# The last stage of a PEER layer: first u tiles split one stage earlier, last rows gathered into free buffers, tile-by-tile final scaling

### Which function is being tuned?

```python
# T = 512 tokens, D = 1024, 8 heads x 16 picks per token, 16384 experts (128 tiles of 128)
def peer_ffn(h, w_query, sub_keys, u, v):
    ...                       # product keys give eidx (T, 128) and gate (T, 128)
    def block(args):
        xt, it, gt = args
        ue = u[it]
        ve = v[it]
        a = jax.nn.gelu(jnp.einsum('nd,ned->ne', xt, ue), approximate=False)
        return jnp.einsum('ne,ned->nd', a * gt, ve)
    ...
x = x + peer_ffn(h2, peer_w_query[layer], peer_sub_keys[layer], peer_u[layer], peer_v[layer])
return rmsnorm(x, final_norm_g)
```

### What does the change do?

The stage ahead (`build_gates`) now also splits u tiles 0 and 1 of the last stage: ScalarE copies the high parts after its second and third last Gelu, each on a semaphore of its own load, and VectorE forms the remainders. The last stage leaves these four operations out, and its semaphore counts shift by two. The rows of the last quad (63) are gathered into the four `u_raw` buffers once the last u tile is split, ahead of those of quad 62; the gathers of a quad signal one semaphore instead of four. At the end VectorE scales token tile 0 before it adds the gathered sums (tile 1), and no longer waits for all additions before the first scaling.

```diff
--- before.py
+++ after.py
@@ -1409,7 +1409,7 @@
         u_hi2, u_lo2 = keep["u_hi2"], keep["u_lo2"]
         keep["picked"] = nc.dram_tensor("picked", [P, 3, GATHERED], F32).ap()
         keep["later"] = ExitStack()
-        keep["u_again"] = keep["later"].enter_context(nc.semaphore("u_again_in"))
+        keep["u_again"] = [keep["later"].enter_context(nc.semaphore(f"u_again_in{i}")) for i in range(USLOTS)]
         hot_j = sb("hot_j", [P, 2, BATCH, P])
         hot_i = sb("hot_i", [P, 2, BATCH, P])
         chunk = sb("chunk", [P, 2, P, CHUNK])
@@ -1463,7 +1463,7 @@
             for e in range(USLOTS):
 
                 sp.wait_ge(s_ulo, TILES - USLOTS - AHEAD + e + 1)
-                sp.dma_start(u_raw[:, e, :, :], dram["peer_u"][e]).then_inc(keep["u_again"], 16)
+                sp.dma_start(u_raw[:, e, :, :], dram["peer_u"][e]).then_inc(keep["u_again"][e], 16)
                 store(TURNS - 1, e)
             sp.wait_ge(s_picked, 16)
             for s in s_st:
@@ -1502,6 +1502,10 @@
                 for e in range(USLOTS):
                     rest_u(it * USLOTS + e + AHEAD, (e + AHEAD) % USLOTS)
             rest_u(TILES - 1, USLOTS - 1)
+            for e in range(2):
+
+                dve.wait_ge(s_uhi, TILES - AHEAD + e + 1)
+                dve.tensor_tensor(u_lo_of(e), u_raw[:, e, :, :], u_hi_of(e).bitcast(F32), ALU.subtract).then_inc(s_ulo, 1)
 
         @block.tensor
         def _(pe):
@@ -1578,6 +1582,10 @@
                 gelu(TURNS - 1, e)
                 if e == 0:
                     split_ahead(TURNS - 1, e)
+                if e in (1, 2):
+
+                    act.wait_ge(keep["u_again"][e - 1], 16)
+                    act.copy(u_hi_of(e - 1), u_raw[:, e - 1, :, :]).then_inc(s_uhi, 1)
     keep["carry"].close()
 
 
@@ -1634,7 +1642,8 @@
         s_u = [sem(f"u5_in{i}") for i in range(E)]
         s_v = [sem(f"v_in{i}") for i in range(E)]
         s_g = [sem(f"g_in{i}") for i in range(2)]
-        s_rows = [sem(f"rows_in{i}") for i in range(VG)]
+        s_rows = [sem(f"rows_in{z}") for z in range(PER + 1)]
+        last_rows = u_raw[:].rearrange("p s k j -> p s (k j)")
         s_uhi, s_ulo, s_act, s_gel = sem("u5_hi_r"), sem("u5_lo_r"), sem("act5_pe"), sem("gel5_r")
         s_vhi, s_vlo, s_wgt, s_whi, s_wlo = sem("v_hi_r"), sem("v_lo_r"), sem("wgt_r"), sem("w_hi_r"), sem("w_lo_r")
         s_out, s_quad = sem("out_pe"), sem("quad_pe")
@@ -1690,7 +1699,7 @@
                 for e in range(E):
                     if inside(kind, e, 4):
                         n, s, _ = tile_of(it, e, 4)
-                        sp.wait_ge(s_ulo, it * E + e + 1)
+                        wait(sp, s_ulo, it * E + e - 1)
                         sp.dma_start(u_raw[:, s, :, :], dram["peer_u"][bass.ds(n, 1), :, :, :]
                                      .rearrange("a p k j -> p (a k) j")).then_inc(s_u[s], 16)
                     if inside(kind, e, 3):
@@ -1732,13 +1741,20 @@
                                                 bass.IndirectOffsetOnAxis(ap=spot_i[:, t:t + 1], axis=0)).then_inc(s_spot, 16)
 
             def gather_rows(r):
-                for q in range(r * PER, (r + 1) * PER):
+                if r == ROUNDS - 1:
+
+                    pool.wait_ge(s_ulo, NKEYS - 2)
+                    for j in range(4):
+                        t = token(QUADS - 1, j)
+                        pool.indirect_dma_start(last_rows[:, j, :], None, values,
+                                                bass.IndirectOffsetOnAxis(ap=row_i[:, t:t + 1], axis=0)).then_inc(s_rows[PER], 16)
+                for q in range(r * PER, min((r + 1) * PER, QUADS - 1)):
                     for j in range(4):
                         t, slot = token(q, j), (q % PER) * 4 + j
                         if q >= PER:
                             pool.wait_ge(s_quad, q - PER + 1)
                         pool.indirect_dma_start(rows[:, slot, :], None, values,
-                                                bass.IndirectOffsetOnAxis(ap=row_i[:, t:t + 1], axis=0)).then_inc(s_rows[slot], 16)
+                                                bass.IndirectOffsetOnAxis(ap=row_i[:, t:t + 1], axis=0)).then_inc(s_rows[q % PER], 16)
 
             pool.wait_ge(s_index, 3)
             gather_spots(0)
@@ -1750,7 +1766,10 @@
         @block.scalar
         def _(act):
             def split_u(n, s, turn):
-                wait(act, s_u[s], 16 * turn)
+                if isinstance(turn, int) and turn == 0:
+                    act.wait_ge(s_again[s], 16)
+                else:
+                    act.wait_ge(s_u[s], 16 * turn)
                 wait(act, s_act, n - 1)
                 act.copy(u_hi[:, s % 2, :, :], u_raw[:, s, :, :]).then_inc(s_uhi, 1)
 
@@ -1779,9 +1798,6 @@
                         gelu(n, s)
                         split_w(n, s)
 
-            act.wait_ge(s_again, 16 * E)
-            split_u(0, 0, 0)
-            split_u(1, 1, 0)
             split_v(0, 0, 0)
             gelu(0, 0)
             split_w(0, 0)
@@ -1798,7 +1814,7 @@
         def _(dve):
             def rest_u(n, s):
                 wait(dve, s_act, n - 1)
-                dve.wait_ge(s_uhi, n + 1)
+                dve.wait_ge(s_uhi, n - 1)
                 dve.tensor_tensor(u_lo[:, s % 2, :, :], u_raw[:, s, :, :], u_hi[:, s % 2, :, :].bitcast(F32),
                                   ALU.subtract).then_inc(s_ulo, 1)
 
@@ -1872,8 +1888,6 @@
             dve.tensor_copy(spot_i[:, 0:P], flat[:, 1, 0:P]).then_inc(s_index, 1)
             dve.tensor_scalar(spot_i[:, P:2 * P], flat[:, 1, P:2 * P], float(P), None, ALU.add).then_inc(s_index, 1)
 
-            rest_u(0, 0)
-            rest_u(1, 1)
             rest_v(0, 0)
             weigh(0, 0, 0)
             rest_w(0, 0)
@@ -1885,15 +1899,15 @@
             dve.wait_ge(s_out, NKEYS)
             for m in range(SPOTS):
                 accumulate(2 + m // 2, m % 2, m)
-            dve.wait_ge(s_quad, QUADS)
-            for half in range(2):
-                accumulate(1, half, SUMS + half)
             dve.wait_ge(s_fg, 16)
             for i, t in enumerate(ORDER):
+                if i == 1:
+                    dve.wait_ge(s_quad, QUADS)
+                    for half in range(2):
+                        accumulate(1, half, SUMS + half)
                 dve.wait_ge(s_std, i + 1)
                 dve.reciprocal(rstd[:, i:i + 1], std[:, i:i + 1]).then_inc(s_rstd, 1)
                 dve.wait_ge(s_rstd, i + 2)
-                dve.wait_ge(s_acc, 2 * NT)
                 for half in range(2):
                     c = slice(half * BANK, (half + 1) * BANK)
                     dve.scalar_tensor_tensor(x_sb[:, t, c], x_sb[:, t, c], rstd[:, i:i + 1], fgain[:, c],
@@ -1902,7 +1916,7 @@
         @block.tensor
         def _(pe):
             def activations(n, s):
-                pe.wait_ge(s_ulo, n + 1)
+                wait(pe, s_ulo, n - 1)
                 wait(pe, s_gel, n - 1)
                 for k in range(KD):
                     for a, b in ((u_hi, h2hi), (u_hi, h2lo), (u_lo, h2hi)):
@@ -1928,12 +1942,12 @@
                 pe.wait_ge(s_window, q + 1)
                 if kind == "open" and z == 0 and half_of(it, kind):
                     pe.wait_ge(s_acc, 2)
-                for j in range(4):
-                    pe.wait_ge(s_rows[z * 4 + j], it * 16)
+                final = kind == "tail" and z == PER - 1
+                pe.wait_ge(s_rows[PER if final else z], 16 * 4 if final else it * (16 * 4))
                 for half in range(2):
                     c = slice(half * BANK, (half + 1) * BANK)
                     for j in range(4):
-                        last = pe.matmul(psum[j * COLS:(j + 1) * COLS, SUMS + half, :], window[:, z, j, :], rows[:, z * 4 + j, c],
+                        last = pe.matmul(psum[j * COLS:(j + 1) * COLS, SUMS + half, :], window[:, z, j, :], last_rows[:, j, c] if final else rows[:, z * 4 + j, c],
                                          start=(kind == "open" and z == 0), stop=(kind in ("close", "tail") and z == PER - 1))
                 last.then_inc(s_quad, 1)
```

### Where does the old version spend its time?

The page is one execution under the profiler, slowest core; times in us unless marked ns, Lnnn a source line. Parts: engine busy times, 40 slices in busy tenths (PEclk is TensorE's granted clock), DMA queues, the critical chain, the costliest instruction groups (busy, mean ns, idle before and its releaser), DMA issues. The chain is left out here.

```text
span 1916.0 us, 32083 instructions
## 1 busy us (share of the span) xinstructions
PE 1762.7 (92%) x11464; PEld 1456.3 (76%) x11464; DVE 1109.7 (58%) x2245; ACT 780.1 (41%) x1268; POOL 954.5 (50%) x743
## 2 busy tenths in 40 slices
PE   7979857979999996888998999999999999999996
PEld 5867724449998896888997877778787777878774
DVE  3662678236679999885444545554555545455453
ACT  5333326333333343434443444444444444444442
POOL 3473621006577792000003767666676666766662
PEclk9989969889999997889998999999999999999998
DMA  5211150015444463466777999999999999999995
GB/s 179 99 53 58 18 183 25 1 58 176 158 157 157 124 190 108 160 242 218 228 229 255 328 342 327 335 343 330 329 330 341 338 327 334 326 344 330 333 320 181
DMA packets 166004, 427.22 MB, mean 223 GB/s; under 512 B 23456, under 2 KB 74400, under 8 KB 165280
## 3 DMA queue, kind: packets, MB, share of 16 engines
q1 hardware_dynamic: 118992, 273.20, 43.2%
q0 software_dynamic: 45056, 134.38, 19.0%
q10 hardware_dynamic: 1872, 18.56, 2.4%
HBM read 390.02 MB, written 36.04 MB: 222 GB/s over the span
## 5 line engine op out<-in xcount | busy, mean ns | idle before, releaser
L1740 POOL DMA_INDIRECT rows<-in_peer_v,row_i x256 | 281.8, 1101 | 198.3 <-PE psum L1936 129.9
L1731 POOL DMA_INDIRECT spot<-acts_first,spot_i x256 | 300.5, 1174 | 83.0 <-issue 77.4
L1909 PE MATMUL psum<-h2hi,u_hi 128*128 128x256 f32 x1024 | 294.2, 287 | 8.6 <-DVE u_lo L1802 8.6
L1909 PE MATMUL psum<-h2lo,u_hi 128*128 128x256 f32 x1024 | 291.1, 284 | 0.0
L1909 PE MATMUL psum<-h2hi,u_lo 128*128 128x256 f32 x1024 | 290.4, 284 | 0.0
L1909 PEld LDWEIGHTS psum<-h2hi,u_hi 128*128 128x128 f32 x1024 | 195.9, 191 | 63.0 <-DVE u_lo L1802 31.5
L1919 PE MATMUL psum<-v_hi,w_lo 128*128 128x512 f32 x512 | 202.7, 396 | 0.0
L1919 PE MATMUL psum<-v_lo,w_hi 128*128 128x512 f32 x512 | 202.1, 395 | 0.0
L1919 PE MATMUL psum<-v_hi,w_hi 128*128 128x512 f32 x512 | 201.9, 394 | 0.0
L1802 DVE TENSOR_TENSOR u_lo<-u_raw,u_hi 128x1024 fp32r<-128x1024 f32 x128 | 157.5, 1231 | 71.3 <-ACT u_hi L1755 71.3
L1813 DVE TENSOR_TENSOR wgt<-gel,g_in 128x256 f32<-128x256 f32 x128 | 55.4, 433 | 246.8 <-ACT gel L1765 246.8
(11 more groups left out here) (242 smaller groups left out, 4069.3 us busy)
## 6 DMA issues: line engine op xcount, KB each, us to landing
u_raw<-in_peer_u SPq DMA_DIRECT2D x256, 512.0 KB, 4.2
v_raw<-in_peer_v SPq DMA_DIRECT2D x128, 512.0 KB, 6.6
acts_first<-gel SPq DMA_DIRECT2D x128, 128.0 KB, 2.0
gates<-chunk ACTq DMA_DIRECT2D x4, 4096.0 KB, 12.3
g_in<-gates SPq DMA_DIRECT2D x64, 256.0 KB, 2.9
wring<-in_w_in SPq DMA_DIRECT2D x24, 512.0 KB, 3.6
wq_raw<-in_w_query SPq DMA_DIRECT2D x16, 512.0 KB, 5.7
w_out<-in_w_out SPq DMA_DIRECT2D x1, 4096.0 KB, 18.7
```

The lines of the kernel that those rows point to most:

```text
L1731: pool.indirect_dma_start(spot[:, t:t + 1], None, spots, bass.IndirectOffsetOnAxis(ap=spot_i[:, t:t + 1], axis=0)).then_inc(s_spot, 16)
L1740: pool.indirect_dma_start(rows[:, slot, :], None, values, bass.IndirectOffsetOnAxis(ap=row_i[:, t:t + 1], axis=0)).then_inc(s_rows[slot], 16)
L1909: last = pe.matmul(psum[:, ACTS + s % 2, 0:DENSE], a[:, s % 2, k, :], b[:, k, GATHERED:T], start=(k == 0 and a is u_hi and b is h2hi), sto ...
```

### How long did it take before?

| | us |
|---|---|
| median of 3 runs | 1917.18 (1903.87 to 1917.84) |
| the profiled execution's own time | 1917.83 |
| its span | 1916.0 |
| TensorE matmul busy in the span | 1762.7 (92%) |
| VectorE busy | 1109.7 (58%) |
| ScalarE busy | 780.1 (41%) |
| GpSimd busy | 954.5 (50%) |

### What did the forecast say?

The prediction took TensorE to pace the last stage except at its two ends. Start 5 us and end 10.5 us (sum 15.5), plus 2 us for fewer waits, led from 1917.2 to 1900 us, range 1886 to 1906.

### What happened to the run time?

The kernel needs nearly the same time, 0.45% less.

Over 22 runs each, the changed kernel takes 1906.33 us (median; 1892.66 to 1911.33) and the kernel before 1914.97 us (1900.64 to 1919.77): ratio 0.9955, 95% interval 0.9935 to 0.9975, so 0.25% to 0.65% faster. The gain of 8.64 us is about half of the 17 us forecast, and the time lies just above the range.

A forecast was written before the change was run, and what follows sets the result against it.

The forecast's parts named there:

- The work at the stage's start: Start of last stage: splitting two u tiles one stage earlier brings first gate product to about 1037, 5 us gained.
- The work at the stage's end: End of last stage: early gathers and earlier scaling end the last scaling at about 1902.5 instead of 1913.0, 10.5 us gained.
- Fewer waits on semaphores: Inside the rounds: three waits fewer before each of 62 quads give 0 to 4 us more, taken as 2 us.
- The way to slower that was named: Both stage ends: joint u loads, ScalarE work holding the preceding stage, early gathers delaying quad 62; 1922 us, slower 0.03.

### Why the gain was half of the forecast

The main cause: two chains meet at the first group of four gathered tokens (quad 0), and the change shortened only one. TensorE reached that quad 4.6 us earlier, but the quad's rows are brought by GpSimd's gathers, whose chain starts with the last stage's block and lost no operation. The rows came 45.35 us after the block's start in the changed kernel and 46.45 us in the kernel before, where TensorE had already waited 0.89 us for them. With the rows of the first two quads gathered ahead of the second round's activations ("spots"), the changed kernel's stage took 869.25 us in place of 875.61; the same reordering of the unchanged kernel brought 1.0 us.

- **The work at the stage's start (forecast: 5 us gained; measured: 0.5 us lost).** This is the step that failed. The prediction held that TensorE sets the pace of the whole stage but for its two ends, so that splitting two u tiles one stage earlier would shorten it by the 5 us by which the first gate product came earlier. The first half held: the product came 6.62 us after the block's start in place of 11.78. The failed half is that the 5 us were put into the sum without asking which wait ends last further on. The trace of the kernel before showed it: from the block's start to quad 0 the chain of waits ran through GpSimd's gathers and not through TensorE, and TensorE waited 0.89 us for the rows there, its only pause of over 0.3 us between its first matmuls of the stage and the last rounds. The wait is small, but it means that TensorE already came ahead of the rows; the slack of the gathers was nil. With the split alone the kernel took 1916.43 us against 1913.12 us for the kernel before (ratio 1.0008, interval 0.9979 to 1.0037).
- **Idle time cost more than itself.** Behind the wait of 4.40 us the granted clock went to half, and the quad's matmuls took 3.08 us in place of 1.92. With the slow matmuls behind them that ate the 1.10 us by which the rows came earlier, and 0.5 us more. With the split alone the wait was 7.45 us, the quad took 3.64 us, and the stage came out 3.3 us longer than before.
- **The work at the stage's end (forecast: 10.5 us; measured: 10.57 us in the trace).** Every part held: GpSimd had the room for four early gathers, the last quad's matmuls ran behind those of the two quads before, and one token tile's scaling moved ahead of the last additions. The last scaling ended 11.90 us after the first of these three quads began, and the prediction's sum has 12.0. With this part alone the kernel was faster by the same ratio as with the whole change, 0.9955.
- **Fewer waits on semaphores (forecast: 2 us; measured: nothing).** No row stood behind this term. The 59 steps from the second quad to the sixty-first took 789.8 us in both kernels (1090.17 to 1879.98 before, 1077.73 to 1867.55 after).
- **The way to slower that was named** (loads issued together, the longer end of the preceding stage, the early gathers in the way of the quad before) did not occur. With the rows of the first quads earlier, the start gave 5.8 us with these same loads. The preceding stage went from the last of the remainders that both kernels compute there to the block's start in 9.97 us as against 9.99. After the early gathers GpSimd still idled 2.02 us before it could fetch the rows of the quad before. What held the gain back was on GpSimd too, but at the stage's start.

So of the 17 us, 10.6 came at the end and 0.5 were lost at the start. The traces' difference for the stage (10.06 us) agrees with the medians' 8.64 us within the interval of the ratio, which is 4.8 to 12.4 us of 1914.97. That the time lies only 6.3 us above the forecast 1900, though the gain is 8.5 us short, is luck: the three times that the forecast started from have a median 2.2 us above that of the 22 runs.

Two statements of the Trainium skill bear on how this could have been read. Its page Perfetto Trace Analysis, section "DMA Instruction — SWDGE (GPSIMD)", says that the bar of such an instruction ends when the descriptors are made and not when the data have arrived; the trace agrees: the gather of rows that counted had a bar of 1.17 us and landed 9.49 us after its start. Here GpSimd was busy for 50% of the span before, and its gathers were still the chain that ended last. Its page TensorE: Matmul & The Clock Gate, section "Part 1: The HAM clock gate", gives this gate two states, half and full clock; the trace agrees: granted 1.00 and 0.50 in whole stretches, with matmuls of 512 columns starting every 0.23 us or every 0.43 us.

### What carries over to other kernels?

When work is taken off the start of a pipeline, follow every engine's own chain to the first place where they meet again, and read the slack there. Here a wait of 0.89 us said that there was none, so the gain stopped there until the other chain was reordered too. Compare traces from a common event of the stage, not from the start of the span, when a program's runs differ by more than the gain. At the end of this kernel nothing followed that could take a gain back, and a sum of durations came within 0.1 us.

### What was not expected of the hardware?

TensorE's clock fell to half around a short pause too. In the changed kernel it worked from 1017.43 on, paused for 1.96 us before the first output matmuls at 1025.38, and was granted 0.63 from 1025.4 to 1027 and 0.50 from 1027 to 1029; the 12 output matmuls took 4.46 us (1025.38 to 1029.84) in place of 2.79 us in the kernel before (1044.60 to 1047.39). So 1.7 of the microseconds that the split ahead saved were already gone before quad 0.

The length of the pause alone does not tell. An idle time of 2.84 us just ahead of 1017.43 had not brought the clock down: it was 1.00 from 1017.4 to 1025.4. The same idle time (2.83 us) stood ahead of the block in the two other kernels with the split ahead. There the first matmuls ran partly at half the clock (0.50 from 1028.9 to 1032.2 with the split alone, 0.50 from 1029.9 to 1036.7 with the first rows gathered earlier), and the 12 output matmuls, behind pauses of 0.42 and 0.65 us, ran at 1.00. Which matmuls pay for a pause thus differed between kernels whose TensorE did the same work up to there; why is not shown.
